# Ten products of the gated recurrence, moved from VectorE to GpSimd in the first tile

## The edit

The products of tile 0 are put on GpSimd's list, and the orders of ScalarE, VectorE and GpSimd in tiles 0 and 1 are written anew; SyncE's is as it was. The operation, its operands and its waits are the same on either engine. On VectorE the ten `o` of tile 0 are gone, on GpSimd ten `y` are there, and a few neighbours change places. The strings are cut to their changed beginnings.

```diff
-PRG_POOL = (2,)
+PRG_POOL = (0, 2)
...
     "ACT": (
-        "1324xxxxxxxxhhhhhhhhhcgcgcgcgvrsvrwscwgcgvrstiewvrstiecwffqgcgvrstievwrstiecffwqgcgvrstiewvrstiecfwfgqcgvrstiewvrstfewif"
-        "vsrqtisvrticgeeffcwwqgvrstiewvftserfiqcwgvrstievwfstreifaqbvtrsiewfwvtresfiqwabtsevrfivrswxawbtiexftqeifcgtieafbqxabxaba"
+        "1324xxxxxxxxhhhhhhhhhcgcgcgcgvrsvrwscwgcgvrstiewvrstiecwffqgcgvrstiewvrstiecffwgqcgvrstiewvrstiecffwgqcgvrstiewvrstfewif"
+        "vsrqtisvrticegeffcwqgwvrstiewvfstreifcqwgvrstievwfsrtieafbqvtrsiewfwvrtseifwqabtsevrfivrswaxbtweifxqtiecftgeifaqbaxbxaba"
...
     "DVE": (
-        "01425xnxnxnxdxnxnhxnxnndhhhdhhdhpgupbgubpgubpgubvsvsccpgubpgubvsicvsicpumbzgpomgzuobvsicvsipcumbzgpomgzuobvsicvsipcugbmm"
-        "zpozugbovsicvsGcisvmmzzosvpgiouibpccmmzguGbvsoczisoHvimmpczguvbscozsivoimmzzoyvsYcciovsimmczzosyYovivcscxnyiYxnmmzzopigi"
+        "01425xnxnxnxdxnxnhxnxnndhhhdhhdhpgupbgubpgubpgubvsvsccpgubpgubvsicvsicpumbzgpmzgubvsicvsipcgumbzpmzgubvsicvsipcgumbzpmzg"
+        "ubvsicvsGcisvmmzzsivpigubpcmmzguGbcvszciHsvipmuczgbvsomczsivoimmzzovsyYccivsoicmmzzosyYovivcsxncyiYxnmzmoizpogiubmmzzoox"
...
     "POOL": (
-        "wwww1wwrhrxxxxwxxxxwwwwwukhhuakaukhhaukwasrswrukhhaukwasrwsrukhhzaukzsarwwsrukhhzaukzsarsrukhhazukzwasrswrwsrzzsrukhhauk"
-        "zsarwzsrukzhshrazsrzzsrwmsrzzmswwrsrxmxzzukhazzxxwmmwwmmwmmwmmmmmllllosrlolsrlloxomxmsrukhasrllzyzysruokhaxxlsrlukohasru"
+        "wwww1wwrhrxxxxwxxxxwwwwwukhhuakaukhhaukwasrswrukhhaukwasrwsrukhhyuzzyaaksrwwsrukhhayuzzyksarsrukhhayuzyzwskarswrwsryzzys"
+        "rukhhaukyzsarwzysrukhhzsarszrzzsrwmsrzzmswwrsrxmxzzukhazzxxwmmwwmmwmmwmmmmmllllosrlolsrlloxomxmsrukhasrllzyzysruokhaxxls"
```

More of the change, by code:

```diff
@@ L94 @@
     "DVE": (
-        "01425xnxnxnxdxnxnhxnxnndhhhdhhdhpgupbgubpgubpgubvsvsccpgubpgubvsicvsicpumbzgpomgzuobvsicvsipcumbzgpomgzuobvsicvsipcugbmm"
-        "zpozugbovsicvsGcisvmmzzosvpgiouibpccmmzguGbvsoczisoHvimmpczguvbscozsivoimmzzoyvsYcciovsimmczzosyYovivcscxnyiYxnmmzzopigi"
-        "uobmmzzooxyxnnYyYyYyYyYyYyYyYyYyYyYttttONvsttOcvstNtOcxNynOYNixnyYvscpgubvstictmmzzsvpgcOuNbxistxvtnnpcOguNbivsmmpzzguib"
-        "vscpcgubivsmmpzczguibvspcugbipmuzbmzigisvmtzsmtztvOtcvNsOyYNccivsycYivsmmzyozYciovscivsymYzcomizovsyciYmmzvsoczyoiYxxnvs"
@@ L99 @@
[L99 to L102, removed]
@@ L103 @@
-        "nxnpugbmmzpzuogbttoaaTpOgNutbtaTpOuNgbttaTpOuNgbtatTpOuNgbapugbapugbavsvsccyYvscivsycYivsmmzyozYciovscivsymYzcomizovsyci"
-        "YmmzvsoziycoYvsciyYmmzzooiyiYmmpzzguobpoguabttaTpOuNgbtatTpOuNgbtatTpOuNgbtatTpOugbNapugbapugbayYyYyYyYyYyYyYyYttttttOtt"
-        "NllONOONN"
+        "01425xnxnxnxdxnxnhxnxnndhhhdhhdhpgupbgubpgubpgubvsvsccpgubpgubvsicvsicpumbzgpmzgubvsicvsipcgumbzpmzgubvsicvsipcgumbzpmzg"
+        "ubvsicvsGcisvmmzzsivpigubpcmmzguGbcvszciHsvipmuczgbvsomczsivoimmzzovsyYccivsoicmmzzosyYovivcsxncyiYxmnzmoizpogiubmmzzoox"
@@ new lines @@
+        "ynxYnyYyYyYyYyYyYyYyYyYyYttttONvsttOcvstNtOcxNynOYNixnyYvscpgubvstictmmzzsvpgcOuNbxistxvtnnpcOguNbivsmmpzzguibvscpcgubiv"
+        "smmpzczguibvspcugbipmuzbmzigisvmtzsmtztvOtcvNsOyYNccivsycYivsmmzyozYciovscivsymYzcomizovsyciYmmzvsoczyoiYxxnvsnciyYmmzzo"
+        "oiyixYnxnpugbmmzpzu0gbtotoaTpaOugbtNtaTpOugbNtatTpOuNgbtatTpOuNgbapugbap1ugbavsvsccyYvscivsycYivsmmzyozYciovscivsymYzcom"
+        "izovsyciYmmzvsozyxoincYxvsnciyYmmzzooiyixYnxnpugbmmzpzuogbtotaaTpOgNutbtaTpOuNgbttaTpOuNgbtatTpOuNgbapugbapugbavsvsccyYv"
@@ new lines @@
+        "scivsycYivsmmzyozYciovscivsymYzcomizovsyciYmmzvsoziycoYxxnvsnciyYmmzzooiyixYnpxungbmmpzzogutbtoaaTpOgNutbtaTpOgNutbtaTpO"
+        "uNgbttaTpOuNgbapugbapugbavsvsccyYvscivsycYivsmmzyozYciovscivsymYzcomizovsyciYmmzvsoziycoYxxnvsnciyYmmzzooiyixYnxnpugbmmz"
+        "pzuogbttoaaTpOgNutbtaTpOuNgbttaTpOuNgbtatTpOuNgbapugbapugbavsvsccyYvscivsycYivsmmzyozYciovscivsymYzcomizovsyciYmmzvsoziy"
+        "coYvsciyYmmzzooiyiYmmpzzguobpoguabttaTpOuNgbtatTpOuNgbtatTpOuNgbtatTpOugbNapugbapugbayYyYyYyYyYyYyYyYttttttOttNllONOONN"
@@ L106 @@
     ),
     "POOL": (
-        "wwww1wwrhrxxxxwxxxxwwwwwukhhuakaukhhaukwasrswrukhhaukwasrwsrukhhzaukzsarwwsrukhhzaukzsarsrukhhazukzwasrswrwsrzzsrukhhauk"
-        "zsarwzsrukzhshrazsrzzsrwmsrzzmswwrsrxmxzzukhazzxxwmmwwmmwmmwmmmmmllllosrlolsrlloxomxmsrukhasrllzyzysruokhaxxlsrlukohasru"
-        "yzzykahsrukhasruyzzkyhasrukhaukhyzyzasrlyzlylolzrssromsrmsrzzmsrsrmzzsrmszzmxxsmzzxmxkhzkzhrrkohkohkohkohkkhhsrsrmsrsrms"
-        "rzzmsrsrmzzsrmszrzxmxsrmzzxmxkhzkzhkohkohkohkohkhkhsrsrmsrsrmsrzzmsrsrmzzsrmszrzmxxsrmzzxmkxhkzzhkohkohkohkohkhkhsrsrmsr"
@@ L112 @@
-        "srmsrzzmsrsrmzzsrmszrzmxxsrmzzxmxkhzkzhkohkohkohkohkhkhsrsrmsrsrmsrzzmsrsrmzzsrmszzmsmzzmkzzhkhkohkohkohkohkkmmmmmmmmlll"
-        "lollooo"
+        "wwww1wwrhrxxxxwxxxxwwwwwukhhuakaukhhaukwasrswrukhhaukwasrwsrukhhyuzzyaaksrwwsrukhhayuzzyksarsrukhhayuzyzwskarswrwsryzzys"
+        "rukhhaukyzsarwzysrukhhzsarszrzzsrwmsrzzmswwrsrxmxzzukhazzxxwmmwwmmwmmwmmmmmllllosrlolsrlloxomxmsrukhasrllzyzysruokhaxxls"
+        "rlukohasruyzzykahsrukhasruyzzkyhasrukhaukhyzyzasrlyzlylolzrssromsrmsrzzmsrsrmzzsrmszzmxxsmzzxmxkhzkzhrrkohkohkohkohkkhhs"
@@ L114 @@
+        "rsrmsrsrmsrzzmsrsrmzzsrmszrzxmxsrmzzxmxkhzkzhkohkohkohkohkhkhsrsrmsrsrmsrzzmsrsrmzzsrmszrzmxxsrmzzxmkxhkzzhkohkohkohkohk"
+        "hkhsrsrmsrsrmsrzzmsrsrmzzsrmszrzmxxsrmzzxmxkhzkzhkohkohkohkohkhkhsrsrmsrsrmsrzzmsrsrmzzsrmszzmsmzzmkzzhkhkohkohkohkohkkm"
+        "mmmmmmmllllollooo"
     ),
```

## The computation

```python
h = _rmsnorm(x, g_norm) * (1 + scale) + shift             # scale, shift, gate from c @ w_ada
sc_b, sc_c, sc_v, sc_g, rg_v, rg_g, m_a, m_b = split(h @ w_in)      # 1024 x 8704
u   = causal_conv3(sc_c * sc_v)
y_a = (sc_b * u * silu(sc_g)) @ sc_w_out
v   = causal_conv4(rg_v)                                  # width 1280
r, i = sigmoid(v @ blockdiag(w_a)), sigmoid(v @ blockdiag(w_x))
a   = exp(-8 * r * softplus(-lam))
hs  = recurrence(h_t = a_t * h_{t-1} + sqrt(1 - a_t**2) * i_t * v_t)
y_b = (hs * silu(rg_g)) @ rg_w_out                        # the product of this study: hs * silu
out = _rmsnorm(x + gate * ((sigmoid(m_a) * y_a + sigmoid(m_b) * y_b) @ w_out), g_final)
```

## The kernel as it stood

| | |
|---|---|
| time, median of 3 runs | 1464.36 us (1464.28 to 1464.56) |
| profiled execution | 1461.33 us, span 1459.4 us on the slowest core |
| spans of the eight cores | 1455.1 to 1459.4 us |
| busy: TensorE, VectorE, ScalarE, GpSimd | 95%, 68%, 59%, 27% |
| chain that ended last | TensorE 88%, DMA 4%, VectorE 3%, issue 3% |
| granted clock, mean of the cores | 0.993 to 0.996 |

### Its profile

The page is one execution under the profiler, slowest core; times in us unless marked ns, Lnnn a source line. Parts: engine busy times, 40 slices in busy tenths (PEclk is TensorE's granted clock), DMA queues, the critical chain, the costliest instruction groups (busy, mean ns, idle before and its releaser), DMA issues.

```text
span 1459.4 us, 23724 instructions; the slowest of 8 cores (1455.1 to 1459.4 us)
## 1 busy us (share of the span) xinstructions
PE 1390.2 (95%) x6608; PEld 633.0 (43%) x6608; DVE 998.4 (68%) x1477; ACT 863.6 (59%) x1290; POOL 396.2 (27%) x615
## 2 busy tenths in 40 slices
PE   0899999999999999999999999999999999999996
PEld 0444444434444444444444444444444444444442
DVE  1467999831579887877587866877577775877514
ACT  2337689822456778862688437883488625873211
POOL 2333433322436562221122101221022211221013
PEclk9999999999999999999999999999999999999998
DMA  9999994968457346566445764367445664436611
GB/s 203 188 193 213 215 241 98 220 135 191 151 173 240 124 149 210 184 208 197 144 151 155 234 193 150 123 198 221 164 150 176 204 205 150 141 126 186 198 65 72
DMA packets 61879, 253.03 MB, mean 173 GB/s; under 512 B 21556, under 2 KB 21684, under 8 KB 42168
## 3 DMA queue, kind: packets, MB, share of 16 engines
q1 hardware_dynamic: 52760, 217.18, 44.6%
q0 software_dynamic: 8416, 32.25, 14.7%
q10 hardware_dynamic: 576, 2.10, 0.5%
HBM read 240.23 MB, written 39.33 MB: 192 GB/s over the span
## 4 chain that ended last, share of the span: by engine, by line
PE 88%; DMA 4%; DVE 3%; issue 3%; ACT 1%; POOL 0%; DVEq 0%; SPq 0%; another core or an unknown queue 0%; ACTq 0%; POOLq 0%
PE bank L762 59%; PE bank L865 9%; PE bank L879 8%; PE bank L859 7%; PE bank L845 2%; PE bank L836 2%; DMA sgb_s<-x 2%; DMA ring_s<-wm 1%; DVE vbuf_s L1202 1%; DMA rowsb_s<-wm 1%; PE bank L808 1%; PE pst L795 0%; ACT hT_s L941 0%; DVE cmb_s L1228 0%; DVE prg_s L1271 0%
## 5 line engine op out<-in xcount | busy, mean ns | idle before, releaser
L762 PE MATMUL bank<-hT_s,ring_s 128*128 128x512 bf16 x3968 | 876.5, 379 | 4.3 <-ACT hT_s L941 2.0
L762 PEld LDWEIGHTS bank<-hT_s,ring_s 128*128 128x128 bf16 x3968 | 387.6, 98 | 473.3 <-issue 6.7
L1202 DVE SCALAR_TENSOR_TENSOR vbuf_s<-rbuf_s,cst_s,vbuf_s 128x512 f32<-128x512 f32 x240 | 193.5, 806 | 79.0 <-ACT rbuf_s L973 61.1
L865 PE MATMUL bank<-prg_s,ring_s 128*128 128x512 bf16 x600 | 139.3, 379 | 0.0
L1440 POOL TENSOR_TENSOR merged_s<-ubuf_s,gbuf_s 128x512 bf16<-128x512 f32 x56 | 83.5, 1492 | 203.2 <-DVE gbuf_s L1286 189.6
L950 ACT ACTIVATE pbuf_s<-bank 128x512 f32<-128x512 f32 x64 | 38.1, 595 | 152.1 <-PE bank L762 150.6
L987 ACT ACTIVATE vbuf_s<-bank,cst_s 128x512 f32<-128x512 f32 x80 | 62.1, 776 | 77.9 <-PE bank L762 74.3
L1063 ACT ACTIVATE ubuf_s<-bank,prm_s 128x512 f32<-128x512 f32 x64 | 43.9, 686 | 106.3 <-PE bank L762 106.2
L1278 DVE SCALAR_TENSOR_TENSOR ubuf_s<-ubuf_s,bank 128x512 f32<-128x512 f32 x64 | 43.7, 683 | 90.8 <-PE bank L859 90.6
L859 PE MATMUL bank<-pa_s,ring_s 128*128 128x512 bf16 x432 | 102.1, 379 | 0.0
L1257 DVE TENSOR_TENSOR_SCAN gx_s<-gx_s,hst_s 128x512 f32<-128x512 f32 x80 | 101.0, 1277 | 0.2 <-POOL hst_s L1427 0.2
(11 more groups left out here) (163 smaller groups left out, 1828.5 us busy)
## 6 DMA issues: line engine op xcount, KB each, us to landing
ring_s<-wsc SPq DMA_DIRECT2D x83, 1024.0 KB, 6.3
ring_s<-wsc SPq DMA_DIRECT2D x48, 1088.0 KB, 5.8
xb_s<-x SPq DMA_DIRECT2D x59, 512.0 KB, 5.3
out<-vbuf_s SPq DMA_DIRECT2D x22, 512.0 KB, 7.9
ring_s<-wall POOLq DMA_DIRECT2D x8, 1024.0 KB, 48.5
wsc<-ring_s SPq DMA_DIRECT2D x8, 1024.0 KB, 12.6
ring_s<-wm POOLq DMA_DIRECT2D x6, 1088.0 KB, 13.5
wsc<-ring_s SPq DMA_DIRECT2D x6, 1088.0 KB, 8.5
```

What stands on the lines that cost most here:

```text
L762: ins = e.matmul(bk[:, :], lhsT=ws[:, o:o + 128], rhs=hT[i % 2][:, kc, :], start=(kc == 0), stop=(kc == 7))
L865: ins = e.matmul(bk[:, :], lhsT=ws[:, o:o + 128], rhs=prg[:, i % 2, kc, :], start=(kc == 0), stop=(kc == NRC - 1))
L1202: e.scalar_tensor_tensor(out=v_, in0=rb_[:, t:t + TT], scalar=cst[:, C_RGW + 4 * j + t:C_RGW + 4 * j + t + 1], in1=v_, op0=ALU.mult, op1=A ...
```

## On the chip

Change in run time: +0.34%.

The changed kernel took 1469.33 us (median of 5), against 1464.36 us: the ratio is 1.0034, with an interval of 1.0023 to 1.0045. It is slower, by 5 us.

A forecast was written before the change was run, and what follows sets the result against it. TensorE's 7.2 us of waits for VectorE up to 300 us were taken as the ceiling of the gain, but for the slice from 290 us. The terms 2.2 + 1.3 - 0.5 = 3.0 us gave 1461.4 us, range 1457.0 to 1466.0.

The forecast's parts named there:

- VectorE is the engine behind TensorE's gaps: Tile 0's products, 125 to 235 us: VectorE busy 9.82 of 10 us from 200 us; TensorE's queue waits 7.2 us in all.
- The ten products of 0.683 us taken off VectorE, 6.8 us: Tile 0, 125 to 235 us: VectorE loses 6.8 us of products; GpSimd gets ten of 1.270 us, 12.7 us.
- The 2.2 us that the prediction gave back at the copies: Up to 300 us: half of TensorE's 4.3 us of waits for VectorE's copies into cmb goes away, a gain of 2.2 us.
- GpSimd has room: Where tile 0's products run: GpSimd, busy 3.80 to 5.20 of 10 us, can take 12.7 us of products.
- The 1.3 us given back at tile 1's own product: At 294 us: TensorE's 2.9 us wait for tile 1's product, which stays on VectorE, shrinks by 1.3 us.
- The 0.5 us set against the change for gx buffers that come free later: Tiles 0 and 1: a loss of 0.5 us for later gx buffers and GpSimd's tile 1 duties behind a product.
- the rival by which such buffers delay each gate: Tile 0: ten gates each start some 0.6 us later, TensorE's waits grow 3 to 4 us, 1468 us; chance of slower 0.17.
- nothing changes after the opening: From about 400 us on TensorE is busy without a gap, so time can only come out of the opening.

## Afterwards

### Why the prediction was wrong

The prediction was 1461.4 us, in a range of 1457.0 to 1466.0; the kernel took 1469.33 us, 0.34% slower than before (interval 0.23% to 0.45%).

**The main cause.** While GpSimd multiplies two tiles in SBUF, VectorE's operations whose tensors all lie in SBUF stand still for much of that time: a conv tap of 0.74 us took 1.53 to 1.80 us, two copies of 0.57 us took 1.70 us. Taking ten products off VectorE saved it 6.8 us, and its other operations grew by some 11 us between 100 and 320 us (what they take beyond the same operation undisturbed, their stretching, went from 8.3 to 19.4 us on the median core). The copies into cmb, an input of the gates' matmuls on TensorE, came later and not earlier: TensorE waited 8.0 us for them instead of 4.3. In the worst place it stood 3.8 us, and right after that its granted clock was at half, 1.2 GHz in place of 2.4, for 3.4 us on six of the eight cores, for 6.8 us on one and not at all on one. The longer waits and the lower clock make up the 5.9 us that TensorE's way to its first use of a product grew by.

Two runs show that it is the reading. With each of the ten products on GpSimd replaced by two memsets of the same tile, in the changed order, the kernel was level with the one before (1.0004, interval 0.9994 to 1.0015). With GpSimd multiplying two constant weight tiles, and the true buffers given back at once by a product of 16 columns, the loss was there whole (1.0033, interval 1.0021 to 1.0046). The memsets hold GpSimd 10.8 us in sum where the products hold it 14.8 us, so a small share of its being held longer isn't excluded; but with products of 16 columns, which held it 4.3 us, TensorE reached its first use of a product no sooner than with the memsets (195.3 and 195.1 us). The Trainium skill, in "SBUF — State Buffer", section "Who interferes with whom", states the rule: a VectorE instruction with two SBUF inputs contends with a GpSimd instruction that reads SBUF, not with one that only writes it. The runs agree, 18.2 and 19.4 us of stretching with the reads and 11.6 us without. What the stalls cost hangs on the order too: with two of VectorE's operations swapped and the stretching still at 18.6 us, the loss was 0.12%.

**Point by point.**

- That VectorE is the engine behind TensorE's gaps held: 3.6 us of TensorE's added waits are for VectorE's copies, and 0.8 us are for a copy on ScalarE that itself waits for VectorE's taps.
- The ten products of 0.683 us taken off VectorE, 6.8 us, are the step that failed: they were counted as net relief. The 2.2 us that the prediction gave back at the copies became 3.7 us more waiting. The trace of before had the sign: VectorE's own product ranged from 664 to 919 ns and GpSimd's from 1265 to 1758, though every one does the same work.
- That GpSimd has room was true of its time and beside the point: 3.80 to 5.20 busy microseconds of ten say nothing of whom those microseconds hold up.
- The 1.3 us given back at tile 1's own product failed too: that wait was 2.9 us and is 2.8 us. It ends a short chain of roots, scan and product, and in the trace of before VectorE already stood idle for 1.59 us ahead of that chain, waiting for ScalarE's roots, so VectorE's lead could not shorten it.
- The 0.5 us set against the change for gx buffers that come free later, and the rival by which such buffers delay each gate, to 1468 us: the time was near, the mechanism was not. With the buffers freed early the time was not better (1.0033 against 1.0034), though TensorE's way to its first use of a product was 1.7 us shorter.
- The rewritten orders were described but given no price. With the new orders and the products back on VectorE the kernel was at 1.0019 (interval 1.0008 to 1.0029), 2.4 us in the stretch up to the first use of a product; with the order of before and only the engine changed that stretch grew by 3.7 us. One place in the order counts for much: a scan of 1.28 us set ahead of the copies that TensorE waits for. Swapping the two back brought the changed kernel from 1.0034 to 1.0012 of the kernel before. The same order with products of 16 columns waits 1.2 us at most for a copy, so the scan cost as much as it did because the stalls had used up the slack.
- That nothing changes after the opening held: from tile 1's last use of a product to the end it was 1048.7 us and became 1047.8 us.

What stays open: how much of the 2.4 us of the orders is stretching (12.4 us against 8.3 us in that run) and how much is the place of single operations; and what short products would give in the order of before.

### What to carry to other kernels

Before moving an elementwise product from a full VectorE to an idle GpSimd, look in the trace for a GpSimd operation of that kind and at what VectorE did under it: the relief is the moved time less that stretching, here 6.8 less some 11 us. Work for GpSimd is best work that only writes, or that lies under VectorE operations with a PSUM input, which took 0.66 to 0.69 us with a product beside them and without. An order that puts anything ahead of the operation that TensorE waits for is priced with the delays that the same change brings.

### What the runs showed of the hardware

- A GpSimd product of 128x512 float32 took 1.27 us where VectorE took 0.68; under each other both grow, GpSimd's to 2.03 us and VectorE's scan from 1.27 to 2.10 us.
- Even with VectorE's full relief and hardly a stall by the moved products (cut to 16 columns) the kernel gained no more than 0.24%, and perhaps nothing (0.9989, interval 0.9976 to 1.0001): in these orders VectorE's 6.8 us were worth little to TensorE.
- Copies in bf16 with a single SBUF input are held up as well: 0.29 us alone, and two of them 1.70 us under one product of 1.25 us.
- A memset of 128x512 bf16 took 0.52 to 0.56 us on GpSimd, and VectorE's operations beside it kept their length: the tap 0.74 us, the scan 1.26 us.
- After TensorE had stood 3.8 us, its granted clock fell to half on seven of eight cores, for 3.4 us on six of them and 6.8 us on one; before, with 1.3 to 1.6 us of waiting at most on seven cores, it was 1.00 there on all eight.
